# Attention by values: probabilities in high and low halves through three F32R passes, residual parked in DRAM

**Trace summary.** One profiled execution on the slowest core, in us unless ns is written; L12 is line 12 of the kernel. 1 busy time (PEld: TensorE's weight loads), 2 busy tenths in 40 slices (PEclk: granted clock), 3 DMA queues, 4 the chain that ended last, 5 costly groups with the idle time before them and its releaser, 6 DMA issues.

```text
span 2167.1 us, 29887 instructions
## 1 busy us (share of the span) xinstructions
PE 2140.4 (99%) x11302; PEld 1812.5 (84%) x11302; DVE 1466.3 (68%) x2030; ACT 999.3 (46%) x1372; POOL 941.6 (43%) x262
## 2 busy tenths in 40 slices
PE   8999999999999999999999999999999999999998
PEld 6888888888898898788788898898788888898897
DVE  6999998767556467888968556467666515556462
ACT  5353554524343345666656243344566524343343
POOL 2444455544553544333324554554412244553552
PEclk9999999999999999999999999999999999999999
DMA  5333332422222233222222233332312222333331
GB/s 201 98 107 107 107 113 87 141 97 97 97 98 98 98 105 111 72 78 59 58 78 92 97 104 97 98 108 70 103 53 63 74 79 96 97 98 98 102 112 69
DMA packets 229746, 206.88 MB, mean 95 GB/s; under 512 B 13952, under 2 KB 218368, under 8 KB 229504
## 3 DMA queue, kind: packets, MB, share of 16 engines
q1 hardware_dynamic: 227904, 201.46, 29.7%
q10 hardware_dynamic: 1728, 3.83, 0.5%
HBM read 196.35 MB, written 2.10 MB: 92 GB/s over the span
## 4 chain that ended last, share of the span: by engine, by line
PE 82%; issue 13%; POOL 3%; DVE 1%; DMA 0%; ACT 0%; POOLq 0%; SPq 0%; ACTq 0%; DVEq 0%
PE ps L2049 15%; PE ps L2050 15%; PE ps L2051 15%; PE ps L2263 6%; PE ps L2261 6%; PE ps L2262 6%; POOL w_lo L650 3%; PE ps L2084 3%; PE ps L2083 3%; PE ps L2082 3%; PE ps L2607 2%; PE ps L2568 1%; PE ps L2596 1%; PE ps L2703 1%; PE ps L2705 1%
## 5 line engine op out<-in xcount | busy, mean ns | idle before, releaser
L650 POOL TENSOR_TENSOR w_lo<-raw,w_hi 128x2048 fp32r<-128x2048 f32 x144 | 694.8, 4825 | 926.7 <-ACT w_hi L702 907.3
L702 ACT ACTIVATE w_hi<-raw 128x2048 fp32r<-128x2048 f32 x144 | 275.9, 1916 | 528.5 <-PE ps L2051 352.9
L2049 PE MATMUL ps<-FH,w_hi 128*128 128x512 f32 x528 | 208.3, 395 | 0.0
L2050 PE MATMUL ps<-FL,w_hi 128*128 128x512 f32 x528 | 208.3, 395 | 0.0
L2051 PE MATMUL ps<-FH,w_lo 128*128 128x512 f32 x528 | 208.2, 394 | 0.0
L2049 PE MATMUL ps<-XH,w_hi 128*128 128x512 f32 x512 | 203.2, 397 | 0.0
L2050 PE MATMUL ps<-XL,w_hi 128*128 128x512 f32 x512 | 202.0, 395 | 0.0
L2051 PE MATMUL ps<-XH,w_lo 128*128 128x512 f32 x512 | 202.0, 395 | 0.0
L663 POOL TENSOR_TENSOR w_lo<-raw,w_hi 128x1024 fp32r<-128x1024 f32 x39 | 107.6, 2758 | 198.3 <-ACT w_hi L893 198.3
L1606 DVE TENSOR_TENSOR ps<-ps,rst 128x1024 f32<-128x1024 f32 (+1 forms) x52 | 55.4, 1066 | 171.1 <-PE ps L2051 122.1
L1342 DVE SCALAR_TENSOR_TENSOR ps<-UP,vec,ps 128x512 f32<-128x512 f32 x224 | 148.6, 744 | 0.0
(11 more groups left out here) (438 smaller groups left out, 5854.9 us busy)
## 6 DMA issues: line engine op xcount, KB each, us to landing
raw<-in_w SPq DMA_DIRECT2D x64, 512.0 KB, 4.3
raw<-in_mlp_w_up SPq DMA_DIRECT2D x64, 512.0 KB, 4.4
raw<-in_mlp_w_down SPq DMA_DIRECT2D x64, 512.0 KB, 4.3
raw<-in_w_in SPq DMA_DIRECT2D x56, 512.0 KB, 4.6
raw<-in_mla_w_o SPq DMA_DIRECT2D x16, 512.0 KB, 4.7
raw<-in_w_b_out SPq DMA_DIRECT2D x16, 384.0 KB, 4.1
raw<-in_w_a_out SPq DMA_DIRECT2D x8, 512.0 KB, 4.4
raw<-in_w_o SPq DMA_DIRECT2D x8, 512.0 KB, 3.9
```

What stands on the lines that cost most here:

```text
L650: pool.tensor_tensor(w_lo[:, s], raw[:, s], w_hi[:, s].bitcast(F32), ALU.subtract)\
L702: act.activation(w_hi[:, s], raw[:, s], ACT.Copy).then_inc(hi_done, 1)
L2049: pe.matmul(dst, his[k], xh[k], start=start and k == 0, stop=False)
L2050: pe.matmul(dst, his[k], xl[k], start=False, stop=False)
```

**Old kernel.**

| what | us |
|---|---|
| median of three executions (2168.79 to 2169.59) | 2168.84 |
| the profiled execution's own time | 2168.88 |
| its span | 2167.1 |
| TensorE busy | 2140.4 (99%) |
| VectorE busy | 1466.3 (68%) |
| ScalarE busy | 999.3 (46%) |
| GpSimd busy | 941.6 (43%) |
| attention and its neighbours, 1535 to 1745: TensorE / VectorE / ScalarE busy of 210 us | 209.4 / 133.3 / 119.8 |

**Reference program.**

```python
def block(args):                       # one block of 128 queries
    qn, qr, start = args
    s = jnp.einsum('bqhd,bkhd->bhqk', qn, k_nope) + jnp.einsum('bqhr,bkr->bhqk', qr, k_rope)
    s = s.astype(jnp.float32) * scale
    q_pos = start + jnp.arange(QBLOCK, dtype=jnp.int32)
    s = jnp.where(key_pos[None, :] <= q_pos[:, None], s, -jnp.inf)
    p = jax.nn.softmax(s, axis=-1).astype(v.dtype)
    return jnp.einsum('bhqk,bkhv->bqhv', p, v)
...
return o @ w_o                          # h = h + this, then the MLP
```

**Modification.** The probabilities and the values are split into fp32r high and low halves. ScalarE writes the high halves where it wrote the fp32 copies, and VectorE subtracts them from PSUM for the low halves, under semaphores of their own. Turned probabilities of the first three blocks of keys lie so that one product takes all queries of a block of keys: 512, 384 and 256 columns. `weigh` runs three such passes (high x high, low values x high, high values x low), and the product of the last keys with the last queries stays in fp32, with a copy of its own on ScalarE. The new tiles lie over the residual X, which is written to DRAM after the second MLP and read back after the last weighing.

```diff
--- before.py
+++ after.py
@@ -134,7 +134,8 @@
         small, _ = place("small", [P, 128], F32)
         tmp, a_tmp = place("tmp", [P, 4, T], F32)
         rst, a_rst = place("rst", [P, 2, T], F32)
-        X, _ = place("X", [P, KD, T], F32)
+        X, a_x = place("X", [P, KD, T], F32)
+        x_keep = nc.dram_tensor("x_keep", (P, KD, T), F32).ap()
         XH, a_xh = place("XH", [P, KD, T], F32R)
         XL, _ = place("XL", [P, KD, T], F32R)
         S = top[0]
@@ -206,10 +207,19 @@
         base = S + 16 * TILE
         KN, _ = place("KN", [P, 4, T], F32, base)
         QN, _ = place("QN", [P, 4, T], F32, base + 4 * TILE)
-        VT, _ = place("VT", [P, TB, 512], F32, base + 8 * TILE)
+        VTH, _ = place("VTH", [P, 3, 512], F32R, base + 8 * TILE)
+        VTL, _ = place("VTL", [P, 3, 512], F32R, a_x)
+        VT3, _ = place("VT3", [P, 512], F32, base + 11 * TILE)
         TRIANGLE = TB * (TB + 1) // 2 * P
         PM, _ = place("PM", [P, 2, TRIANGLE], F32, base + 12 * TILE)
-        PT, _ = place("PT", [P, TRIANGLE], F32, base + 17 * TILE)
+        PTH, _ = place("PTH", [P, TRIANGLE], F32R, base + 17 * TILE)
+        PTL, _ = place("PTL", [P, TRIANGLE], F32R, a_x + 3 * TILE)
+        PT3, _ = place("PT3", [P, P], F32, a_x + 6 * TILE)
+
+        def turned_row(t, b):
+
+            return bass.AP(t.tensor, t.offset + b * P, [t.ap[0], [3 * P, min(b + 1, 3)], [1, P]])
+
         QS, _ = place("QS", [P, 4, T], F32R, base + 20 * TILE)
         KRAW, _ = place("KRAW", [P, T], F32, base + 22 * TILE)
         KRH, _ = place("KRH", [P, T], F32R, base + 24 * TILE)
@@ -273,6 +283,8 @@
             "t_made": ("z_scaled", 8), "t_hi": ("vg_lo", 12), "t_lo": ("v_done", 12), "part_done": ("lru_m", 12),
             "part_kept": ("lru_done", 15), "u_y": ("mu_add", 7), "u_f": ("xc_done", 8), "u_fh": ("uh_done", 8),
             "u_fl": ("yb_evac", 8), "root_2": ("ch_done", 2), "d_scaled": ("v_part", 36),
+            "a_ptl": ("mu_mm", 1), "pt3_done": ("mu_done", 1), "vt_low": ("var_mm", 1),
+            "x_parked": ("r_row", 1), "x_unparked": ("r_diag", 4),
             "h_tb": ("lam_abs", 2), "h_pt": ("lam_e", 1),
         }
 
@@ -318,6 +330,11 @@
 
             stages = kinds[kind_of[n]]
             return sig(n, what), value + sum(signals(m, what) for m in stages[:stages.index(n)])
+
+        def turned_blocks(b):
+
+            n = min(b + 1, 3)
+            return ps[:, 4 + b % 2, 0:n * P].rearrange("p (j t) -> p j t", j=n)
 
         def half_at(c, j=1):
 
@@ -609,6 +626,9 @@
                 load_latent(i + 1)
             c_o = FIRST["mwo"]
             for n in range(8):
+                if n == 4:
+                    sp.wait_ge(*att("a_pv", 1 + HEADS_M))
+                    sp.dma_start(X[:], x_keep).then_inc(ff_sem("x_unparked"), 16)
                 load1(n + c_o, n % 2, a["mla_w_o_2"], P * n, 16)
                 if n == 0:
                     cross_queries(3)
@@ -1118,6 +1138,8 @@
                     act.wait_ge(*at(n, "t", k + 1))
                     act.activation(hi[:, k], W[:, 2 + k], ACT.Copy).then_inc(sig(n, "hi"), 1)
 
+            act.wait_ge(*at("mlp1", "dn", 36))
+            act.dma_start(x_keep, X[:]).then_inc(ff_sem("x_parked"), 16)
             small_squares("cq", CQ)
             split_hi(c + 3, 1)
             small_rest("cq", CQ, CQH)
@@ -1147,7 +1169,7 @@
                         act.wait_ge(*att("vt_mm", 3 * i + b + 1))
                     else:
                         act.wait_ge(halves, half_at(2 * i + c + 1, 1))
-                    act.activation(VT[:, b], ps[:, 4 + b], ACT.Copy).then_inc(att("vt_done", 0)[0], 1)
+                    act.activation(VTH[:, b] if b < 3 else VT3[:], ps[:, 4 + b], ACT.Copy).then_inc(att("vt_done", 0)[0], 1)
 
             def head_group(i, more=True):
                 for h in range(4):
@@ -1168,7 +1190,9 @@
                     for b in blocks:
                         act.wait_ge(*att("a_pt", 16 * i + 4 * h + b + 9))
                         act.wait_ge(*att("a_pv", 4 * i + h + 1))
-                        act.activation(PT[:, rows(b)], ps[:, 4 + b % 2, 0:(b + 1) * P], ACT.Copy).then_inc(att("a_ptc", 0)[0], 1)
+                        if b == 3:
+                            act.activation(PT3[:], ps[:, 5, 3 * P:4 * P], ACT.Copy).then_inc(ff_sem("pt3_done"), 1)
+                        act.activation(turned_row(PTH[:], b), turned_blocks(b), ACT.Copy).then_inc(att("a_ptc", 0)[0], 1)
 
                 def out_hi(h):
                     act.wait_ge(*att("a_pv", 4 * i + h + 2))
@@ -1197,6 +1221,8 @@
                     queries_act(i + 1, (3,))
                 out_hi(3)
 
+            act.wait_ge(*ff("x_parked", 16))
+            act.wait_ge(*at("n_kv", "lo", KD))
             queries_act(0, range(2))
             rope_act(0, 0)
             queries_act(0, (2,))
@@ -1982,30 +2008,52 @@
                     dve.tensor_tensor(AL[:, bass.ds(4 * i + h, 1)], ps[:, 6:7], AH[:, bass.ds(4 * i + h, 1)].bitcast(F32),
                                       ALU.subtract).then_inc(att("al_done", 0)[0], 1)
 
+                def values_low(blocks):
+
+                    for b in blocks:
+                        dve.wait_ge(*att("vt_done", 4 * i + b + 1))
+                        dve.tensor_tensor(VTL[:, b], ps[:, 4 + b], VTH[:, b].bitcast(F32), ALU.subtract)\
+                            .then_inc(ff_sem("vt_low"), 1)
+
+                def turned_low(h, blocks):
+
+                    for b in blocks:
+                        dve.wait_ge(*att("a_pv", 4 * i + h + 1))
+                        dve.wait_ge(*att("a_ptc", 16 * i + 4 * h + b + 3))
+                        dve.tensor_tensor(turned_row(PTL[:], b), turned_blocks(b), turned_row(PTH[:], b).bitcast(F32),
+                                          ALU.subtract).then_inc(ff_sem("a_ptl"), 1)
+
+                values_low(range(2))
                 row_max(0, range(TB))
                 scale_rows(0, range(TB))
+                values_low((2,))
                 for h in range(1, 4):
                     row_max(h, (0, 1))
+                    turned_low(h - 1, (0, 1))
                     if h >= 2:
                         out_lo(h - 2)
                     scale_rows(h, (0,))
                     row_max(h, (2,))
+                    turned_low(h - 1, (2, 3))
                     scale_rows(h, (1, 2))
                     row_max(h, (3,))
                     scale_rows(h, (3,))
                 out_lo(2)
-                if more:
-                    rope_dve(i + 1, 0)
+                turned_low(3, range(TB))
                 out_lo(3)
                 if more:
-                    rope_dve(i + 1, 1)
+                    for p in range(2):
+                        rope_dve(i + 1, p)
 
             for p in range(2):
                 rope_dve(0, p)
+            dve.sem_inc(ff_sem("a_ptl"), 2)
+            dve.wait_ge(*ff("x_parked", 16))
             with dve.Fori(0, 3) as i:
                 head_group(i)
             head_group(3, more=False)
 
+            dve.wait_ge(*ff("x_unparked", 16))
             sum_scaled("mwo", 1, att("al_done", 1 + HEADS_M), "n_mlp2", "mlp_norm_2", 8, XH2, XL2)
 
             mlp_dve("mlp2", None)
@@ -2590,8 +2638,9 @@
                         t = 16 * i + 4 * h + b
                         pe.wait_ge(*att("a_pm", t + 1))
                         pe.wait_ge(*att("a_ptc", t + 1))
+                        pe.wait_ge(*ff("a_ptl", t + 1))
                         if h == 0 and b < 2:
-                            pe.wait_ge(*att("vt_done", 4 * i + b + 1))
+                            pe.wait_ge(*ff("vt_low", 3 * i + b + 1))
                         for j in range(b + 1):
                             mm = pe.transpose(ps[:, 4 + b % 2, j * P:(j + 1) * P],
                                               PM[:, h % 2, rows(b)][:, j * P:(j + 1) * P], ident[:])
@@ -2601,11 +2650,22 @@
 
                     pe.wait_ge(*att("al_done", 4 * i + h + 1))
                     pe.wait_ge(*att("vt_done", 4 * i + 4))
-                    for b in range(TB):
-                        pe.wait_ge(*att("a_ptc", 16 * i + 4 * h + b + 3))
-                        for j in range(b + 1):
-                            mm = pe.matmul(ps[:, 6, b * P:(b + 1) * P], VT[:, j, h * P:(h + 1) * P],
-                                           PT[:, rows(b)][:, j * P:(j + 1) * P], start=j == 0, stop=j == b)
+                    pe.wait_ge(*ff("vt_low", 3 * i + 3))
+                    pe.wait_ge(*att("a_ptc", 16 * i + 4 * h + 6))
+                    cols = slice(h * P, (h + 1) * P)
+
+                    def weighed(v, p, start=False):
+                        for j in range(3):
+                            mm = pe.matmul(ps[:, 6, j * P:4 * P], v[:, j, cols], p[:, 4 * j * P:(3 * j + 4) * P],
+                                           start=start and j == 0, stop=True, skip_group_check=True)
+                        return mm
+
+                    weighed(VTH, PTH, start=True)
+                    weighed(VTL, PTH)
```

(4 more changed lines are left out.)

**Effect.** Change in run time: +0.88%.

The kernel after takes 2188.34 us against 2169.06 us: 1.0088 times as long, 95% interval 1.0077 to 1.0099, slower by 19 us. The profiled execution took 2188.36 us.

A forecast was written before the change was run, and what follows sets the result against it. TensorE was taken to set the attention's time, with VectorE's added subtractions lengthening a head's period. A loss of 1.8 us a group, 7 us over four groups, gave 2176 us, range 2164 to 2184.

The forecast's parts named there:

- The residual parked in DRAM: Parking the residual, 2 MB out and 2 MB in, lies beside long TensorE stages; nothing was counted for it.
- VectorE as the new limit: In attention, VectorE's added subtractions make seven to eight microseconds a head replace a period below seven.
- the 0.85 us behind the exponential: VectorE's idle during an exponential's round trip, 0.85 us, stays exposed because nothing new stands there.
- The size in a group: Attention, group of four heads: third weighing ends 2.4 us later, fourth head keeps 0.6 us, so 1.8 us lost.
- The low halves themselves: First group: VectorE's low halves that the third weighing's last pass waits for end near 1581.4; the pass ends at 1581.9.
- The fourth head: Last head of a group, with TensorE's query products around it, keeps its saving of 0.6 us.
- The saving on TensorE: Weighing of values: a head costs 1.8 us instead of 2.39, 0.6 us less; 16 heads would give back 9 us.
- the low halves of the values: VectorE in attention: each of three value blocks costs 0.6 us; two exposed ones add 1.2 us in the first group.
- The rival of the prediction: VectorE's low halves fit into idle time, ahead of TensorE; 9 us come back whole, 2160 us; chance of faster 0.22.

**Why the prediction was wrong: slower as forecast, but by 19 us and not 7.**

The change makes the kernel 19 us slower (2188.3 against 2169.1 us), and two things make up the loss. VectorE, which gets four more subtractions a head, sets the period of a head: about 11 to 12 us. And a wait for the parked residual stands on VectorE ahead of the signal that frees TensorE's banks: 7.75 us. TensorE's own saving, some 7 us, does not show in the time.

- **The residual parked in DRAM.** The prediction said that it lies beside long TensorE stages and counted nothing for it. This is the step that put the time outside the range. The transfer is hidden indeed: with the wait moved behind the signal that the banks are free, the same 2 MB read ran beside a full TensorE and the kernel took 2180.6 us, 7.75 us less. What was missed is the order of VectorE's instructions: a wait for data that only its first addition needs stood ahead of, and so held back, a signal that TensorE needed at once. TensorE stood still for 5.1 us and then ran at a granted clock of 0.50 for 4.4 us. The diff showed the order.

- **VectorE as the new limit.** That seven to eight microseconds a head would replace a period below seven, and that the 0.85 us behind the exponential would stay exposed, was right in kind: 8.16 us against 6.77, with 0.84 us exposed. With these low halves left out and TensorE's work unchanged, the kernel took 2176.3 us, 12.1 us less, and the period was back at 6.81 us. From that, 6.81 plus 1.54 us of subtractions less the 0.28 us of idle that they fill makes 8.07 us; 0.1 us more is a wait for ScalarE's copy. The Trainium skill, "VectorE: DVE Perf Modes", section "The perf-mode tier table", gives a two-tensor operation with a PSUM operand the slowest of the engine's rates. The trace agrees: the subtraction took 292 ns for 128 columns and 550 for 384, about 1 ns a column, while the scaling of one tensor in SBUF took 288 ns for 128 and 487 for 512, about half as much a column.

- **The size in a group.** The sum gave a loss of 1.8 us for a group of four heads, and 2.8 were measured (49.65 against 46.86 us). The low halves themselves ended near where they were put (1582.4 in the trace, 0.8 of which lies ahead of the attention, against 1581.4 by the sum). But the prediction let the last pass follow them at once, and it did not: TensorE had waited 1.5 us earlier, for the banks, and then still had its own work to do, so the third weighing ended 3.4 us late and not 2.4. That this wait is only the place of the loss was shown by subtracting the first two blocks' low halves earlier: the bank wait fell to 0.4 us, the period only from 8.16 to 8.12, the time by 2.3 us. The fourth head gave back 0.44 us (11.25 against 11.69 us from the end of the third weighing to that of the fourth), where 0.6 were forecast.

- **The saving on TensorE.** The prediction took it that a weighing of 2.39 us would shrink to 1.8, and that 9 us would be on the table if VectorE kept up. The saving was smaller: 2.39 us is how long the weighing's records run, but the next product starts after 2.23 us already, and after 1.81 now. That is 0.42 us a head, 7 us in all. And in the sum none of it came back: with both losses removed TensorE was busy 6.1 us less, waited 5.9 us for turned probabilities where it had waited 0.2, and the kernel took 2169.7 us, the time of before within 0.1%. Two things take it. In the kernel before, TensorE needed 6.77 us for a head, and VectorE's round was 6.81 us long already (5.7 us of work and 1.1 us of waiting for two exponentials); the second and third heads of a group therefore keep their period. And the low halves of the values, which the prediction priced at 1.2 us a group, come ahead of VectorE's work for the second head and put it 0.96 us later, so that the first head ends 0.5 us late and cancels what the fourth gives back. The first of these is seen in the trace of the kernel before and in the run without the turned low halves; the second is read from the trace alone. The rival of the prediction, low halves that fit into idle time and give 2160 us, asked for room that was not there. The Trainium skill, "Perfetto Trace Analysis", section "Identifying the Most-Contended Engine", warns that TensorE's busy share is a poor measure of how close it is to its limit; this trace goes further: even a TensorE that hardly ever waits can hide a second engine that is level with it.

What stays open: how far another order on VectorE, with work behind the third maximum to fill the 0.84 us, would bring the period down, and what the kernel would take without the values' low halves. Neither was tried.

**What to carry to other kernels.**

Before a step is moved to another engine, write down that engine's own round, with its waits for other engines, beside the busy engine's; if the two are level, shortening one gains nothing and adding to the other costs nearly its full time, here 1.4 us a head against 0.4 us saved. When a buffer is parked and fetched again, put the wait for it directly ahead of the first instruction that touches the data, behind every signal that others wait for.

**What the runs showed of the hardware.**

- A standstill cost more than its length: 5.1 us without a product were followed by ten products that took 4.4 us, 0.44 us apart (start to start, 512 columns), where 0.23 us is usual, at a granted clock of 0.50; without the standstill the clock stayed at 1.00 and 7.75 us came back. The Trainium skill, "TensorE: Matmul & The Clock Gate", section "What's actually happening", describes the slow clock as the default that activity releases, and the trace agrees.
- A 2 MB read from DRAM landed 8.3 us after its issue in one run and 9.9 us in another; in a window of 5 us within it the core's DMA engines together moved 422 and 425 GB/s. In the second run, where no wait for it held TensorE back, TensorE was busy 5.00 of 5 us beside it.
